# Rooms for weight loads that open and close part by part, single loads at the start, and the squares' sums moved to GpSimd, in a hybrid attention layer on eight cores

**Profile.** One profiled execution on the slowest core, in us unless ns is written; L12 is line 12 of the kernel. 1 busy time (PEld: TensorE's weight loads), 2 busy tenths in 40 slices (PEclk: granted clock), 3 DMA queues, 4 the chain that ended last, 5 costly groups with the idle time before them and its releaser, 6 DMA issues.

```text
span 954.1 us, 10796 instructions; the slowest of 8 cores (951.8 to 954.1 us)
## 1 busy us (share of the span) xinstructions
PE 807.8 (85%) x4186; PEld 433.1 (45%) x4186; DVE 271.8 (28%) x556; ACT 246.7 (26%) x545; POOL 97.6 (10%) x191
## 2 busy tenths in 40 slices
PE   8999999999999999999999998666666666566665
PEld 6767667776775557776455442111111111111211
DVE  5443343434322344654443212101111111001000
ACT  7531244334333334443243211100000000000000
POOL 2120011411000523433000000000000000000000
PEclk9999999999999999999999999999999999999999
DMA  8999999999999999999999999999999999999995
GB/s 258 328 329 332 292 328 333 339 335 332 334 338 323 309 337 336 324 336 331 326 338 323 344 338 340 338 330 339 337 344 332 337 343 336 337 339 325 344 343 197
DMA packets 49978, 312.59 MB, mean 328 GB/s; under 512 B 5700, under 2 KB 5829, under 8 KB 20552
## 3 DMA queue, kind: packets, MB, share of 16 engines
q1 hardware_dynamic: 49696, 311.36, 97.8%
q10 hardware_dynamic: 232, 0.56, 0.3%
HBM read 311.63 MB, written 0.26 MB: 327 GB/s over the span
## 4 chain that ended last, share of the span: by engine, by line
PE 51%; DMA 44%; SPq 2%; DVE 1%; ACT 1%; issue 1%; DVEq 0%; ACTq 0%
DMA more_raw<-w_half 21%; PE ps L1663 21%; DMA raw<-w_half 14%; PE ps L1653 8%; PE ps L1655 7%; PE ps L1654 7%; DMA more_raw<-w_shared 6%; DMA whi_raw<-w_half 3%; PE ps L1780 3%; PE ps L1635 2%; PE ps L1817 2%; SPq L935 1%; DVE more_wlo L1198 1%; SPq L922 0%; PE ps L1723 0%
## 5 line engine op out<-in xcount | busy, mean ns | idle before, releaser
L1663 PE MATMUL ps<-more_raw,hS 128*64 128x512 f32 x416 | 101.8, 609 | 59.7 <-DMA more_raw<-w_half 56.8
L1653 PE MATMUL ps<-whi,xT_hi 128*128 128x384 f32 (+2 forms) x320 | 118.6, 371 | 3.5 <-DVE wlo L1198 1.8
L1655 PE MATMUL ps<-whi,xT_lo 128*128 128x384 f32 (+2 forms) x320 | 115.9, 362 | 0.0
L947 ACT ACTIVATE tmp<-ps 64x512 f32<-64x512 f32 (+2 forms) x71 | 33.4, 471 | 276.8 <-PE ps L1663 276.1
L1663 PEld LDWEIGHTS ps<-more_raw,hS 128*64 128x64 f32 x416 | 26.6, 136 | 128.2 <-DMA more_raw<-w_half 69.2
L1198 DVE TENSOR_TENSOR more_wlo<-more_raw,whi 128x768 fp32r<-128x768 f32 (+2 forms) x53 | 55.8, 1083 | 93.9 <-ACT whi L947 93.6
L947 ACT ACTIVATE whi<-more_raw 128x768 fp32r<-128x768 f32 (+2 forms) x53 | 47.8, 940 | 96.8 <-DMA more_raw<-w_shared 96.7
L1653 PEld LDWEIGHTS ps<-whi,xT_hi 128*128 128x128 f32 x320 | 60.0, 187 | 24.0 <-issue 7.6
L1663 PE MATMUL ps<-raw,hS 128*64 128x512 f32 x192 | 46.5, 604 | 28.3 <-DMA raw<-w_half 26.9
L1655 PEld LDWEIGHTS ps<-whi,xT_lo 128*128 128x128 f32 x320 | 60.1, 188 | 6.3
L1654 PE MATMUL ps<-more_wlo,xT_hi 128*128 128x384 f32 (+2 forms) x176 | 62.6, 355 | 0.0
(11 more groups left out here) (272 smaller groups left out, 1078.8 us busy)
## 6 DMA issues: line engine op xcount, KB each, us to landing
more_raw<-w_half SPq DMA_DIRECT2D x75, 1024.0 KB, 34.0
raw<-w_shared SPq DMA_DIRECT2D x47, 1024.0 KB, 16.6
more_raw<-w_shared SPq DMA_DIRECT2D x46, 1024.0 KB, 17.2
raw<-w_half SPq DMA_DIRECT2D x34, 1024.0 KB, 33.7
more_raw<-w_shared SPq DMA_DIRECT2D x30, 768.0 KB, 14.8
raw<-w_shared SPq DMA_DIRECT2D x26, 768.0 KB, 15.1
whi_raw<-w_half SPq DMA_DIRECT2D x16, 1024.0 KB, 33.9
whi_raw<-w_shared SPq DMA_DIRECT2D x11, 1024.0 KB, 19.6
```

The source lines that it names most:

```text
L947: return nc.scalar.activation(dst, src, ACT.Copy, **kw)
L1653: nc.tensor.matmul(dst, x_hi, w_hi, start=first and not (shared and t), stop=False, skip_group_check=shared)
L1655: ins = nc.tensor.matmul(dst, x_lo, w_hi, start=False, stop=last, skip_group_check=shared)
L1663: ins = nc.tensor.matmul(dst, x, w_hi, start=c0 + c < 2, stop=c0 + c >= tile.chunks - 2, skip_group_check=True)
```

**Timings so far.**

- median of the timed runs: 957.87 us (2 runs, 956.9 to 958.84)
- the profiled execution's own time: 955.9 us
- its span on the slowest core: 954.1 us (all cores 951.8 to 954.1)
- TensorE (PE) busy: 807.8 us, 85%
- VectorE / ScalarE / GpSimd busy: 271.8 / 246.7 / 97.6 us
- DMA: 312.59 MB, mean 328 GB/s
- queue 1 (the weights), share of 16 engines' span: 97.8%
- granted TensorE clock, all cores: 0.994 to 1.0

**Task.**

```python
xn = rmsnorm(x, attn_norm_g)
proj = xn @ w_in
(cq, ckv, kr, q_nsa, kc, vc, ks, vs, kw, vw, g_nsa, g_merge) = jnp.split(proj, offsets, axis=-1)
# MLA: latents -> heads -> causal attention -> y_mla = o_mla @ w_proj_mla
k_c = compress_blocks(kc, ...)    # gelu(flat @ w1 + b1) @ w2 + b2
v_c = compress_blocks(vc, ...)
# NSA: compressed, selected and windowed attention -> y_nsa = o_nsa @ w_proj_nsa
gm = jax.nn.sigmoid(g_merge)
h = x + (gm[:, :, 0] * y_mla + gm[:, :, 1] * y_nsa) @ w_out
ff = (jax.nn.silu(rmsnorm(h) @ w_ffn_gate) * (rmsnorm(h) @ w_ffn_up)) @ w_ffn_down
return h + ff
```

**Change tried.** It has three parts. (1) Near the end of the first stage the rooms are laid out anew: the pieces of SBUF that adjoin are joined to one row (the ring with the place of the high parts; 36 to 64 KB as one room of seven units), so that a load of two units may lie across them, and every part of a room has its own end: the part of 36 to 44 KB stays open until one step of the compression's transposes, the part of 56 to 64 KB until the next one, 44 to 48 KB until the last unit of vc as before, and 48 to 56 KB has no end in this stage. Some small tiles (waste_mla, cmp_rot, hid_a, hid, hT) move by 2 KB or elsewhere. (2) Units are joined to loads of two from unit 19 on (before, from unit 16 on); the loads ahead of that are single. (3) GpSimd adds the eight pieces of the squares into the first piece, so TensorE's x_sums is 4 matmuls with ones and zeros in place of 16. The sums move from unit 16 to 27 and the means from 17 to 28, the evictions of the first two value tiles are put off (14 and 2 units in place of 3 and 0), the loading of the gains moves from unit 32 to 50.

```diff
@@ -78,7 +78,7 @@
 
 CELL = 128
 KEYS = 3
-ROOM_KB = (None, 72, 32, 0, 116, 36, 56, 108, 18, 64, 32)
+ROOM_KB = (None, 72, 32, 0, 116, 36, 108, 20, 64, 32)
 LOAD_UNITS = 2
 EARLY = (20, 0)
 KV_GROUP, OWN_GROUP = 4, 4
@@ -90,9 +90,11 @@
 
 EMPTY_DVE = 0
 FILL_ACT = 0
-X_SUMS_AT = 16
-X_MEANS_AT = 17
-FIRST_V = 3
+X_ADDS_AT = 17
+X_SUMS_AT = 27
+X_MEANS_AT = 28
+FIRST_V = (14, 2)
+GAINS_AT = 50
 WARM = 6
 CONSTS_AT = 28
 COVER = 12
@@ -134,7 +136,7 @@
         "act": "x_sq x_rows hi free_act comb fill_act fill_hi gn_tanh gates gate exped pt_out o_free hid_tanh ff_tanh x_hi",
         "dve": "lo free_dve fill_dve lat_ms lat_scaled shared_key k_scaled gn_sig negmax probs hid_made cmp_ms "
                "cmp_normed h_ms h_rstd x_lo x_ms gains",
-        "pool": "lat_rstd k_rstd k_roped q_roped q_ready flat_made cmp_rstd h_pow x_own x_rstd",
+        "pool": "lat_rstd k_rstd k_roped q_roped q_ready flat_made cmp_rstd h_pow x_own x_added x_rstd",
         "pe": "used filled scored turned valued x_summed x_meant"}.items():
     for _signal in _signals.split():
         ENGINE_OF[_signal] = _engine
@@ -244,15 +246,15 @@
 
 
 
-    cells = [[[pos, None, first] for cols, pos, first in room for _ in range(cols // CELL)] for room in rooms]
-    ends = {k: u.pos for k, u in ends.items()}
+    cells = [[[pos, None, first, ends[k, j].pos if (k, j) in ends else None] for j, (cols, pos, first) in enumerate(room) for _ in range(cols // CELL)]
+             for k, room in enumerate(rooms)]
     out, seen, latest = {}, set(), -1
     for load in loads:
         n, best = -(-size(load) // CELL), None
         for k, row in enumerate(cells):
-            if k in ends and load.units[-1].pos >= ends[k]:
-                continue
             for c in range(len(row) - n + 1):
+                if any(cell[3] is not None and load.units[-1].pos >= cell[3] for cell in row[c:c + n]):
+                    continue
                 free = max(cell[0] for cell in row[c:c + n])
                 edge = (c > 0 and row[c - 1][0] == row[c][0]) + (c + n < len(row) and row[c + n][0] == row[c + n - 1][0])
                 if best is None or (free, edge) < best[:2]:
@@ -411,7 +413,7 @@
 
     for br, c0 in enumerate((O_VS, O_VW)):
         t = kv_tile(wide(c0, N, per_unit=1 if br == 0 else 2))
-        sc.empty(t, "done_v", "act", later=FIRST_V * (br == 0), br=br)
+        sc.empty(t, "done_v", "act", later=FIRST_V[br], br=br)
 
     t = kv_tile(wide(RANK, RANK))
     sc.empty(t, "done_lat_kv", "act")
@@ -666,32 +668,32 @@
     for c in range(KD):
         sc.made["x", c] = (x_steps[c * X_PIECES // KD], "x_lo")
         sc.made["xs", c] = (x_steps[c * X_PIECES // KD], "x_own")
-    x_sums = sc.add(phase0[X_SUMS_AT], 0, Step("x_sums", ("x_summed", "x_rows"), of=x_steps[-1], squares=x_squares[-1]))
+    x_adds = [sc.add(phase0[X_ADDS_AT], 0, Step("x_add", ("x_added",), of=x_squares[q], q=q)) for q in range(1, X_PIECES)]
+    x_sums = sc.add(phase0[X_SUMS_AT], 0, Step("x_sums", ("x_summed", "x_rows"), of=x_adds[-1]))
     sc.x_means = sc.add(phase0[X_MEANS_AT], 0, Step("x_means", ("x_meant", "x_ms", "x_rstd"), of=x_sums))
     sc.add(phase0[CONSTS_AT + 6], 0, Step("constants", (), ("pe",)))
-    sc.gains = sc.add(phase0[CONSTS_AT + 4], 0, Step("gains", ("gains",)))
+    sc.gains = sc.add(phase0[GAINS_AT], 0, Step("gains", ("gains",)))
     sc.attention_after = [t.done for t in kv if t.banks == kv_banks[1]][-1]
     fk_last = [u for u in cmp_units if u["tile"].lhs == "fk"][-1]
     fk_first = [u for u in cmp_units if u["tile"].lhs == "fk" and u["last"]][0]
+    vc_at = phase0.index(vc_last)
     x_done = [(x_steps[-1], "x_lo"), (x_squares[-1], "x_sq"), (x_steps[-1], "x_own")]
     sc.rooms = [
-        [(RAW_COLS,)],
+        [(RAW_COLS,), (HI_LATE, (mla_uk_last, "used")), (HI_COLS - HI_LATE, (kv_units[-1], "used"))],
         [(2 * UNIT,)],
-        [(3 * UNIT, (jobs[-1]["scores"], "scored")), (UNIT, *[(t, "filled") for t in vc_turns]), (2 * UNIT, *x_done)],
-        [(4 * UNIT, (jobs[PAIRS - 1]["values"], "valued")), (3 * UNIT, (w2v.last, "used"))],
+        [(3 * UNIT, (jobs[-1]["scores"], "scored")), (UNIT, *[(t, "filled") for t in vc_turns])],
+        [(4 * UNIT, (jobs[PAIRS - 1]["values"], "valued")), (UNIT, (kv_units[-1], "used")), (2 * UNIT, (w2v.last, "used"))],
         [(2 * UNIT, (mla_uk_last, "used")), (2 * UNIT, (cmp_v, "free_dve"))],
-        [(3 * UNIT, *x_done)],
-        [(2 * UNIT,)],
+        [(2 * UNIT, *x_done), (UNIT, *x_done), (2 * UNIT, *x_done), (2 * UNIT,)],
         [(UNIT, (sc.x_means, "x_meant"))],
-        [(3 * UNIT, (kv_units[-1], "used"))],
+        [(2 * UNIT, (kv_units[-1], "used"))],
         [(UNIT, *[(t, "filled") for t in joined(kc_turns)])],
         [(3 * UNIT, (fk_last, "used"))],
-        [(HI_LATE, (mla_uk_last, "used")), (HI_COLS - HI_LATE, (kv_units[-1], "used"))],
     ]
 
-    sc.room_ends = {5: vc_last, 6: vc_last, 7: gate_last, 8: fk_first, 9: up_first, 10: start}
+    sc.room_ends = {(5, 0): phase0[vc_at + FLAT_AT + 1], (5, 1): vc_last, (5, 3): phase0[vc_at + FLAT_AT + 2], (6, 0): gate_last, (7, 0): fk_first, (8, 0): up_first, (9, 0): start}
     sc.finish(first, phase0 + phase1 + phase2 + heads_late(yn) + [u for t in wo for u in t.units] + ff + [u for t in down for u in t.units],
-              late=phase0[LEAD])
+              late=phase0[EARLY[0] - 1])
     sc.first_half_unit = wo[0].units[0].pos
     return sc
 
@@ -728,12 +730,9 @@
 
 
         raw_off = (base[0] + 31) // 32 * 32
-        raw_ring = sb("raw", [P, RAW_COLS])
-        wlo_ring = at("wlo", [P, RAW_COLS], F32R, raw_off)
-        whi_off = (base[0] + 31) // 32 * 32
-        whi = sb("whi", [P, HI_COLS], F32R)
-        whi_raw = at("whi_raw", [P, HI_COLS], F32, whi_off)
-        whi_wlo = at("whi_wlo", [P, HI_COLS], F32R, whi_off)
+        raw_ring = sb("raw", [P, RAW_COLS + HI_COLS])
+        wlo_ring = at("wlo", [P, RAW_COLS + HI_COLS], F32R, raw_off)
+        whi = at("whi", [P, HI_COLS], F32R, raw_off + 4 * RAW_COLS)
 
         tables = sb("tables", [P, TABLE_COLS])
         masks = sb("masks", [P, MASK_COLS], BF16)
@@ -762,7 +761,7 @@
         gates = sb("gates", [P, PAIRS, 3])
         mhalf = sb("mhalf", [P, 16])
         eps = sb("eps", [P, 4])
-        ones = sb("ones", [P, P // 4])
+        ones = sb("ones", [P, 4, P // 4])
         share = sb("share", [P, 1])
         msx, rx, hx, nx = (sb(n, [P, 4]) for n in ("msx", "rx", "half_rx", "norm_rx"))
         rx2 = sb("rx2", [P, 1])
@@ -792,11 +791,11 @@
         xT_lo = over("xT_lo", [P, KD, SEQ], F32R, 16)
         kc_turned = over("kc_turned", [P, GROUPS, 3, SEQ], F32, 0)
         vc_turned = over("vc_turned", [P, GROUPS, SEQ], F32, 12)
-        waste_mla = over("waste_mla", [P, 4, MLA_NOPE], BF16, 16)
-        cmp_rot = over("cmp_rot", [CROWS, 4, NSA_ROT // 2], F32, 17)
-        hid_a = over("hid_a", [CROWS, N], F32, 18)
-        hid = over("hid", [CROWS, HID_K + HID_V], F32, 20)
-        hT = over("hT", [P, (HID_K + HID_V) // P, CROWS], F32, 25)
+        waste_mla = over("waste_mla", [P, 4, MLA_NOPE], BF16, 86)
+        cmp_rot = over("cmp_rot", [CROWS, 4, NSA_ROT // 2], F32, 87)
+        hid_a = over("hid_a", [CROWS, N], F32, 20)
+        hid = over("hid", [CROWS, HID_K + HID_V], F32, 22)
+        hT = over("hT", [P, (HID_K + HID_V) // P, CROWS], F32, 27)
         kc = over("kc", [CROWS, DK], F32, 30)
         km = over("km", [P, TT, 2, DK], F32, 0)
         kT_m = over("kT_m", [HALF, 2, 2, 2, SEQ], F32, 3)
@@ -804,9 +803,9 @@
         Q_m = over("Q_m", [P, DK], F32, 15)
         qT = over("qT", [HALF, 2, P], F32, 31)
 
-        rooms = [(k, sum(part[0] for part in room), ROOM_KB[k]) for k, room in enumerate(sc.rooms[:-1]) if k]
-        raw = [raw_ring] + [over(f"more_raw{k}", [P, n], F32, kb) for k, n, kb in rooms] + [whi_raw]
-        wlo = [wlo_ring] + [over(f"more_wlo{k}", [P, n], F32R, kb) for k, n, kb in rooms] + [whi_wlo]
+        rooms = [(k, sum(part[0] for part in room), ROOM_KB[k]) for k, room in enumerate(sc.rooms) if k]
+        raw = [raw_ring] + [over(f"more_raw{k}", [P, n], F32, kb) for k, n, kb in rooms]
+        wlo = [wlo_ring] + [over(f"more_wlo{k}", [P, n], F32R, kb) for k, n, kb in rooms]
         x_raw = over("x_raw", [P, KD, TOKENS], F32, 32)
         lat_kv = over("lat_kv", [P, TT, RANK], F32, 64)
         lat_q = over("lat_q", [OWN, RANK], F32, 32)
@@ -999,6 +998,7 @@
                     ins.then_inc(sem["free_act"], 1)
                 elif k == "done_lat_kv":
                     act.wait_ge(sem["used"], s.past(s["tile"].last, "used"))
+                    act.wait_ge(rows_spread, 1)
                     for t in range(TT):
                         ins = copy(lat_kv[:, t, :], ps[s["tile"].banks[t]][:, :], scale=rx[:, t:t + 1])
                     ins.then_inc(sem["free_act"], 1)
@@ -1500,7 +1500,8 @@
                 return ins
 
             nc.gpsimd.memset(mhalf[:], -0.5)
-            nc.gpsimd.memset(ones[:], 1.0)
```

(18 more changed lines are left out.)

**Estimate beforehand.** The weights' queue was taken to bound the kernel, so only time it loses earlier could be won: 957.9 - 1.3 (rooms) - 1.0 (fewer matmuls, single loads) + 0.3 (later sums, evictions) = 955.9 us, range 952.5 to 959.0 us.

**After the run.** New time over old: 1.0034, so close to no change.

The changed kernel took 960.06 us (median of 19 runs, 957.97 to 978.16) and the kernel before 957.23 us (median of 18) in the same comparison: a ratio of 1.0034, with a 95% interval of 1.0023 to 1.0044. It is slower by some 3 us, where 2 us less was predicted. The profiled execution took 960.9 us, its slowest core spans 958.8 us.

A forecast was written before the change was run, and what follows sets the result against it.

The forecast's parts named there:

- What bounds the end: Behind the attention stages the weights' queue alone sets the end, DMA share 1.00 at 336 to 338 GB/s between 600 and 800 us.
- The new rooms: At the first stage's end, 305 to 315 us, rooms closing later and in parts win 1.3 of 1.6 us.
- fewer matmuls and single loads: At 95 to 105 us, cells freed earlier and in smaller steps win 1 us of the 1.9 us lacking.
- the late dip: Load rate at 305 to 315 us, 48 and 62 GB/s under 336, lacking 0.55 MB or 1.6 us.
- The sums: Twelve fewer x_sums matmuls let TensorE free cells some 1.7 us earlier; counted within 1 us won at 95 to 105 us.
- The later sums and evictions: Third key-value tile's bank waits for sums, means and delayed evictions, and a one-unit room opens eleven units later: 0.3 us lost.
- the strongest way to the other side: Delayed evictions hold TensorE some 5 us at 70 to 90 us, cells come late, ending about 960 us; no chance of its own given.
- The first dip: Load rate at 95 to 105 us, 68 and 62 GB/s under 336, lacking 0.65 MB or 1.9 us, from TensorE lagging behind loads.

**Why the prediction was wrong.**

**What bounds the end: right.** The prediction said that the weights' queue alone sets the end behind the attention stages and that only time which the queue loses earlier counts. The changed kernel has a DMA share of 1.00 from 600 to 800 us like the kernel before, at 335 to 337 GB/s. And when two kernels that differ only in when GpSimd adds the squares were traced on one chip, the one that lagged by 5.1 us in loaded bytes at 330 us still lagged by 5.3 us at the end.

**The new rooms: right that they win, but not where and how much.** It gave the rooms that close later and in parts 1.3 us, by filling a dip of the load rate at 305 to 315 us. The dip is filled (288 and 274 GB/s before, 324 and 338 after). With the rooms alone, cores whose granted clock was 0.985 or more spanned 3.3 us less than those of the kernel before (940.1 against 943.4). The rooms also lift most of the other dip, at 95 to 115 us, from 296 to 324 GB/s (means over cores, on two chips). The prediction had given that one to fewer matmuls and single loads, at 1 us for both; adding the single loads to the rooms won 0.5 us, which is within the noise. And it did not see that the new rooms open a dip of their own: at 165 to 195 us the changed kernel moves 314 GB/s where the kernel before moved 336, and seven traced kernels with the new rooms move 302 to 317 there, but the old rooms with the additions 332. On the first chip that takes some 2.0 us (30 us times 22 of 336 GB/s), about what filling the late dip gives back; both are estimates from the rates.

**The sums: the step that failed.** The prediction counted the move of the squares' sums to GpSimd by what it takes from TensorE, twelve fewer matmuls and 1.7 us, and set this, with the single loads, 1 us to the good. It priced the seven additions that GpSimd takes over at nothing. They are the main cause of the slower time: holding the same additions back by 13 us turned the changed kernel from 1.0038 times the kernel before into 0.9981 times, and leaving them out (16 matmuls on TensorE again) into 0.9973. Cores at full clock (granted 0.985 or more) spanned 945.0 us with the change, 940.8 with the additions held back, 940.2 without them, and 943.4 before the change. The path is this. From 27 to 41 us the additions run beside VectorE's subtractions and nearly double them, from 1222 to 2242 ns a piece of 1024 columns. VectorE has no time to spare there (its idle time ahead of them, 3.1 us before, is gone), since every load up to that point needs its low part. So TensorE stands for 2.4 us between 30 and 35 us in the traced execution, with a mean granted clock of 0.76 in these 5 us and of 0.90 in the next, and starts a matmul every 0.43 us in place of 0.235 until 36 us. It is busy all the time from there to 70 us, so that it can't make this up; cells come free later, and the queue waits for them: it loads 318 GB/s at 60 to 95 us and 299 at 95 to 115 us, where it keeps 335 and 331 with the additions held back (means over the eight cores). So some 4 of the 5 us of lag are there by 115 us. What TensorE saves by the additions can't be seen: with all its matmuls back on TensorE, also at unit 27, the kernel was the fastest of the four.

The Trainium skill, page "SBUF — State Buffer", section "Who interferes with whom", says that a VectorE instruction with two inputs in SBUF contends with a GpSimd instruction that reads SBUF, and calls the shared ports an exclusive lock. By that rule the trace agrees on who gets in whose way: both engines' instructions have two SBUF inputs, and both get longer, VectorE's from 1222 to at most 2587 ns and GpSimd's from 1560 ns with VectorE quiet to 2352 ns. A full exclusion would make the pair take 1222 + 1560 = 2782 ns; with the additions doubled four subtractions took 10.1 us beside them, some 2530 ns each, which is less.

**More additions behind the first** cost nothing. With a twin behind each of the seven, GpSimd added until 56 us in place of 41, and cores of a like granted clock (0.95 to 0.975) spanned 963.9 us for 963.8, although VectorE ran at half its speed in the added stretch too. So it isn't the slower VectorE that costs, but a slower VectorE in a stretch where TensorE waits for it.

**The later sums and evictions** were set at 0.3 us, with a hold-up of TensorE by 5 us at 70 to 90 us as the strongest way to the other side. They cost about 0.9 us (940.5 us with late sums and no additions, 939.6 with the sums at unit 16, cores at full clock; interval of the difference 0.2 to 1.5); TensorE waited 1.1 us at most between 60 and 80 us. That rival ended at about 960 us, and the kernel took 960.06 us: the number fits by luck. The first dip did stay, as that rival had it, but by another cause.

**What stays open.** The parts add up on cores at full clock: the rooms -3.3 us and the move of the sums +5.0, both on one chip, make +1.7, and the whole change measured +1.5 on another. The whole time, which goes by the slowest core, was 2.8 us longer in the first comparison and 2.9 us (medians) on that other chip, where the mean core had +1.5; why the slowest core loses more than the mean one (1.9 us where all cores kept their clock) was not tried. Why the new rooms lift the dip at 95 to 115 us and open the one at 165 to 195 us was not tried either. And the two traces of the first comparison show another course: by loaded bytes the changed kernel is 2.9 us behind at 300 us and, with the late dip filled, only 0.5 us at 330 us; some 2 us more come in small steps until the end, though the DMA share is 1.00 from 600 to 800 us in both, and no run explains them.

**What to carry to other kernels.**

Work moved from a full engine to an idle one isn't free if the idle one shares a path with a third engine: price an addition on GpSimd also by what VectorE does at that time, instruction by instruction. Before such work is placed, look for a stretch where VectorE is ahead of what TensorE needs, and hold the work back until then by a wait; the same seven additions, moved from 27 to 40 us, were worth 4 us there, though VectorE's subtractions were as slow beside them. Better still may be a stretch where VectorE is idle (here 49 to 64 us), which was not tried. When loads wait for cells that TensorE frees, a stall of TensorE at 30 us may be paid at 60 to 115 us, at a place where no engine looks idle: compare the times at which equal amounts have been loaded. The same comparison finds a dip that a new layout opens while it fills another.

**What the runs showed of the hardware.**

- GpSimd's addition of 128x640 float32 took 1560 ns with VectorE quiet and 2350 ns beside a subtraction of 128x1024; that subtraction took 1222 ns alone and 2582 ns beside it (median of four in the kernel with doubled additions). Together they do in some 2.5 us what one after the other would take 2.8.
- After a stall of 2.7 us TensorE's granted clock was down to 0.76 over 5 us, with matmuls that start every 0.43 us in place of 0.235: the lower of its two levels, 1.2 GHz, from 32.4 to about 36 us (granted clock 0.50 in each microsecond from 33 to 36). Such a stall does not always lower it: in the kernel before with only the sums moved to GpSimd, a core whose TensorE waited 2.9 us in one piece, and stood for 4.0 of the 15 us from 25 to 40 us, kept a granted clock of 1.00 throughout and paid all the same.
